# Strengths with the activations moving, pool up and queries in three passes, modulation turned in eight products

**Profiler page.** One profiled execution on the slowest core, in us unless ns is written; L12 is line 12 of the kernel. 1 busy time (PEld: TensorE's weight loads), 2 busy tenths in 40 slices (PEclk: granted clock), 3 DMA queues, 4 the chain that ended last, 5 costly groups with the idle time before them and its releaser, 6 DMA issues.

```text
span 2826.3 us, 38688 instructions
## 1 busy us (share of the span) xinstructions
PE 2727.7 (97%) x13847; PEld 2254.0 (80%) x13847; DVE 1516.2 (54%) x2832; ACT 948.7 (34%) x1654; POOL 733.9 (26%) x646
## 2 busy tenths in 40 slices
PE   7999989999999999999999999999999999999998
PEld 6888677787855788888888889999999978755576
DVE  5752145544459956666322224888888732244544
ACT  4433122223221333333322223333333432344543
POOL 4000032223200013333100004877774200023313
PEclk9999979999999999999999999999999999799999
DMA  4222201102222334454444447999999523411131
GB/s 175 91 95 96 75 30 46 46 16 69 96 82 68 116 123 169 163 219 181 182 145 145 145 166 248 375 368 365 365 359 363 205 89 118 136 34 34 45 120 52
DMA packets 153934, 424.93 MB, mean 150 GB/s; under 512 B 17024, under 2 KB 58112, under 8 KB 152672
## 3 DMA queue, kind: packets, MB, share of 16 engines
q1 hardware_dynamic: 129120, 324.68, 33.1%
q0 software_dynamic: 23264, 69.81, 6.6%
q10 hardware_dynamic: 1440, 29.02, 2.6%
HBM read 355.81 MB, written 65.01 MB: 149 GB/s over the span
## 4 chain that ended last, share of the span: by engine, by line
PE 89%; DVE 6%; ACT 2%; issue 2%; POOL 0%; DMA 0%; DVEq 0%; SPq 0%; ACTq 0%; POOLq 0%
PE ps L1748 88%; PE ps L2236 1%; DVE pick L1468 1%; ACT work L1069 0%; PE ps L1911 0%; DVE ring_lo L1404 0%; DMA acts<-dram_x_in 0%; POOL acts L661 0%; DVE work L1303 0%; DVE work L1423 0%; DVE work L1415 0%; DVE ring_lo L1690 0%; DVE acts L1578 0%; DVE work L1417 0%; DVE acts L1303 0%
## 5 line engine op out<-in xcount | busy, mean ns | idle before, releaser
L1748 PE MATMUL ps<-x_hi,down_hi 128*128 128x512 f32 x1024 | 403.7, 394 | 4.2 <-DVE ring_lo L1404 4.2
L1748 PE MATMUL ps<-x_lo,down_hi 128*128 128x512 f32 x1024 | 398.8, 389 | 0.0
L1748 PE MATMUL ps<-x_hi,ring_lo 128*128 128x512 f32 x1024 | 398.6, 389 | 0.0
L1404 DVE TENSOR_TENSOR ring_lo<-ring,down_hi 128x1024 fp32r<-128x1024 f32 x128 | 156.7, 1224 | 416.4 <-ACT down_hi L892 416.4
L1748 PE MATMUL ps<-work 128*128 128x128 f32 (+9 forms) x2168 | 337.6, 303 | 9.5 <-DVE work L1333 2.9
L1748 PE MATMUL ps<-act_hi,up_hi 128*128 128x384 f32 x1024 | 342.7, 335 | 0.0
L1748 PE MATMUL ps<-act_hi,up_lo 128*128 128x384 f32 x1024 | 342.1, 334 | 0.0
L1748 PE MATMUL ps<-act_lo,up_hi 128*128 128x384 f32 x1024 | 342.1, 334 | 0.0
L1748 PEld LDWEIGHTS ps<-work 128*128 128x128 f32 (+2 forms) x2168 | 273.1, 186 | 77.4 <-issue 41.1
L892 ACT ACTIVATE down_hi<-ring 128x1024 fp32r<-128x1024 f32 x128 | 135.8, 1061 | 531.8 <-PE ps L1748 531.7
L1748 PE MATMUL ps<-xn_lo,w_hi 128*128 128x512 f32 x752 | 299.0, 398 | 0.0
(11 more groups left out here) (370 smaller groups left out, 4430.3 us busy)
## 6 DMA issues: line engine op xcount, KB each, us to landing
ring<-dram_stream SPq DMA_DIRECT2D x433, 512.0 KB, 3.3
hidden<-acts SPq DMA_DIRECT2D x128, 256.0 KB, 2.5
gate_matrix<-work ACTq DMA_DIRECT2D x6, 4096.0 KB, 12.8
work<-hidden SPq DMA_DIRECT2D x32, 768.0 KB, 6.7
work<-gate_matrix SPq DMA_DIRECT2D x32, 768.0 KB, 11.3
mix_gates<-work SPq DMA_DIRECT2D x16, 256.0 KB, 3.9
work<-mix_gates SPq DMA_DIRECT2D x8, 512.0 KB, 8.0
acts<-dram_x_in SPq DMA_DIRECT2D x4, 512.0 KB, 6.0
```

The source lines that it names most:

```text
L1404: v.tensor_tensor(RING_LO[:, a % RING, :], ring[:, a % RING, :], DH[:, a % 2, :].bitcast(f32), ALU.subtract)\
L1748: return nc.tensor.matmul(o, lhsT, rhs, start=start, stop=stop, skip_group_check=True)
```

**Timings so far.**

| | us |
|---|---|
| median of 3 runs | 2820.81 |
| lowest, highest | 2820.69, 2822.92 |
| profiled execution, its own time | 2828.11 |
| its span, first to last instruction | 2826.3 |
| TensorE busy in the span | 2727.7 (97%) |
| VectorE, ScalarE, GpSimd busy | 1516.2, 948.7, 733.9 |

**Task.**

```python
proj = xn @ w_in[l]
xa, qkv, z, beta_logit, a_logit, gate_a, gate_b = jnp.split(proj, SPLIT_POINTS, axis=-1)
y_a = pool_mixer(xa, pool_w[l], pool_scale[l]) @ w_pool_up[l]
y_b = deltanet_branch(qkv, z, beta_logit, a_logit, ...) @ w_dn_up[l]
merged = jax.nn.sigmoid(gate_a) * y_a + jax.nn.sigmoid(gate_b) * y_b
h = h + merged @ w_mix_out[l]
# in the delta branch: write strength and log decay, per token and head
beta = jax.nn.sigmoid(beta_logit); g = -jnp.exp(a_log) * jax.nn.softplus(a_logit + dt_bias)
# in the expert layer, per head
q = (x @ w_query)                       # 1024 x 2048
v1, i1 = lax.top_k(s1, 16); v2, i2 = lax.top_k(s2, 16)   # scores against 128 keys a half
top_score, pos = lax.top_k(cand_score, 16)               # of sums of v1 and v2
# in the second layer
mod = c @ w_ada[l] + b_ada[l]; shift, scale, gate = jnp.split(mod, 3, axis=-1)
```

**Patch.** The pool's up projection becomes a three-pass one: ScalarE writes the scaled pool output as high part `XA_HI`, VectorE the low part `XA_LO` from PSUM, and stream tiles 52 to 55 get high and low parts like those before them. The strengths move ahead of it and are computed the other way round: their weights stay in the array (16 columns of it), the activations move, 24 products of 512 columns into 16 rows. ScalarE copies the rows out, and four transposes bring tokens to partitions, behind the first up tile. The small steps and the gating of the up projection (`gated_pool`) are interleaved. The 24 products that turn the modulation become eight, which read three rows of 65 at once with three columns of the unit matrix. The 16 query tiles become three-pass ones; high parts go to `DH` and, for tile 2, to a buffer of its own, and low parts are made three tiles ahead. The picks leave the query loop: they are done in halves of two token tiles, between the low parts of hidden tiles 3 to 12, and the token loop starts at hidden tile 24 in place of 16 (`TOKEN_TILE`), with six rounds of eight after it in place of seven.

```diff
-        ADA_PART, ADA_BANK = (0, 32, 64), (4, 5, 6)
+        ADA_PART, ADA_BANK = (0, 32, 64), 4
...
+        IN_TILES, DN_TILES, Q_TILES, IN2_TILES, OUT_TILES = 56, 16, 16, 41, 16
...
+        TOKEN_TILE = 24
+        def query_tile(t):
+            return W_NEXTQ if t == 2 else DH[:, t % 2, :]
...
-                nc.scalar.activation(XA[:, g, 16:], ps[:, 4 + g, :], ACT.Copy,
+                nc.scalar.activation(XA_HI[:, g, :], ps[:, 4 + g, :], ACT.Copy,
                                      scale=param("pool_scale")[:, g:g + 1]).then_inc(yt_ready, 1)
+            act.wait_ge(ba_done, 1)
+            nc.scalar.activation(BA_ROWS, ps[0:16, 4, :], ACT.Copy).then_inc(ba_a, 1)
+            tile_high(0, 54, W_HI1)
             act.wait_ge(ba_v, 1)
-            logits = ps[:, 4, 0:64].rearrange("p (c n) -> p c n", c=TT)
+            logits = ps[:, 5, 0:64].rearrange("p (c n) -> p c n", c=TT)
             nc.scalar.activation(beta, logits[:, :, 0:8], ACT.Sigmoid).then_inc(ba_a, 1)
             act.wait_ge(ba_v, 1)
             link(nc.scalar.activation(sp_a, sp_a, ACT.Exp, scale=-1.0))
             nc.scalar.activation(sp_b, sp_a, ACT.Ln, bias=1.0).then_inc(ba_a, 1)
+            tile_high(0, 55, W_HI1)
...
+            def query_high(t):
+                n = nq + t
+                act.wait_ge(w_loaded[n % RING], 16 * (n // RING + 1))
+                if t >= 3:
+                    act.wait_ge(tile_done, n - 1)
+                nc.scalar.activation(query_tile(t), ring[:, n % RING, :], ACT.Copy).then_inc(tile_hi, 1)
...
+                for q in {13: (0,), 14: (1, 2)}.get(t, ()):
+                    query_high(q)
...
+                    if 1 <= hz < 14:
+                        query_high(hz + 2)
+                    elif hz >= 14:
+                        high_down(hz - 14)
...
+            for t in range(30, 54):
                 tile_low(0, t, W_HI1)
-            for d in range(KT):
-                dve.wait_ge(tile_done, 53 + d // 2)
-                v.tensor_tensor(GT[:, d, :], GT[:, d, :], ps[:, d % 4, :], ALU.mult).then_inc(bank_free[d % 4], 1)
-            dve.wait_ge(ba_done, 1)
-            logits = ps[:, 4, 0:64].rearrange("p (c n) -> p c n", c=TT)
+            for g in range(4):
+                dve.wait_ge(yt_ready, g + 1)
+                v.scalar_tensor_tensor(XA_LO[:, g, :], ps[:, 4 + g, :], param("pool_scale")[:, g:g + 1],
+                                       XA_HI[:, g, :].bitcast(f32), ALU.mult, ALU.subtract).then_inc(ba_lo, 1)
+            def gated_pool(u):
+                dve.wait_ge(tile_done, 53 + u)
+                for d in (2 * u, 2 * u + 1):
+                    v.tensor_tensor(GT[:, d, :], GT[:, d, :], ps[:, d % 4, :], ALU.mult).then_inc(bank_free[d % 4], 1)
+            tile_low(0, 54, W_HI1)
+            gated_pool(0)
...
+            dve.wait_ge(ba_done, 2)
+            logits = ps[:, 5, 0:64].rearrange("p (c n) -> p c n", c=TT)
             link(v.tensor_tensor(a_in, logits[:, :, 8:16], over(param("dt_bias"), 1, TT), ALU.add))
             v.scalar_tensor_tensor(sp_a, a_in, -1.0, a_in, ALU.mult, ALU.max).then_inc(ba_v, 1)
-            dve.wait_ge(ba_a, 2)
+            gated_pool(1)
+            dve.wait_ge(ba_a, 3)
             link(v.scalar_tensor_tensor(sp_b, a_in, 0.0, sp_b, ALU.max, ALU.add))
             v.scalar_tensor_tensor(g_log, sp_b, -1.0, over(ea, 1, TT), ALU.mult, ALU.mult).then_inc(ba_v, 1)
+            tile_low(0, 55, W_HI1)
+            gated_pool(2)
             dve.wait_ge(gc_done, 1)
-            v.tensor_copy(gc.rearrange("p c h -> p (c h)"), ps[:, 5, 0:TT * 8]).then_inc(ba_v, 1)
-            dve.wait_ge(ba_a, 3)
+            v.tensor_copy(gc.rearrange("p c h -> p (c h)"), ps[:, 6, 0:TT * 8]).then_inc(ba_v, 1)
+            dve.wait_ge(ba_a, 4)
             v.scalar_tensor_tensor(nbeg, beta, -1.0, egc, ALU.mult, ALU.mult).then_inc(gc_ready, 1)
+            gated_pool(3)
             dve.wait_ge(gc_ready, 1)
...
             dve.wait_ge(ada_turned, 1)
-            for bank, a, b in zip(ADA_BANK, (0, 8, 16), (8, 16, 24)):
-                last = v.tensor_tensor(mod[:, a:b], ps[:, bank, a:b], param("b_ada")[:, a:b], ALU.add)
...
+                for q in {5: (0,), 6: (1, 2)}.get(d, ()):
+                    query_low(q)
...
+            for k in range(KT + 1):
+                if k < KT:
+                    scaled(k, XT, XN, w_ffn).then_inc(norm_part, 1)
+                if k:
+                    dve.wait_ge(x_hi, k)
+                    v.tensor_tensor(XL[:, k - 1, :], XN[:, k - 1, :], XH[:, k - 1, :].bitcast(f32), ALU.subtract)\
+                        .then_inc(x_lo, 1)
...
+            def half_pick(n):
+                h, cs = n // 2, range(2) if n % 2 == 0 else range(2, TT)
+                if n % 2 == 0:
+                    dve.wait_ge(cand_ready, h + 1)
+                top16([CAND[:, c, 0:112] for c in cs], [CAND2[:, c, 0:112] for c in cs],
+                      [TOP[:, c, h, :] for c in cs], [posu[:, c, h, :] for c in cs], cand_used)
             for q in range(16):
+                if q < 13:
+                    query_low(q + 3)
+                elif q < 15:
+                    low_down(q - 13)
                 dve.wait_ge(sc_ready, q + 1)
                 top16([SC[:, q % 2, c, :] for c in range(TT)], [SC2[:, c, :] for c in range(TT)],
                       [V1[:, c, q, :] for c in range(TT)], [i1u[:, c, q, :] for c in range(TT)], topk_done)
-                if q % 2 == 0 and q:
-                    pick(q // 2 - 1)
-                if q in (12, 13, 14):
-                    low_down(q - 12)
-            low_down(3)
-            pick(7)
-            low_down(4)
-            dve.wait_ge(cand_used, 8)
+            low_down(2)
+            for n in range(16):
+                half_pick(n)
+                if n % 3:
+                    low_down(3 + n // 3 * 2 + n % 3 - 1)
+            dve.wait_ge(cand_used, 16)
             dve.wait_ge(topk_done, 16)
...
+            pe.wait_ge(ba_lo, 2)
+            for k in range(KT):
+                ks = slice(k * 16, (k + 1) * 16)
+                last = three(ps[0:16, 4, :], BA_HI[:, ks], BA_LO[:, ks], X_HI1[:, k, :], X_LO[:, k, :], k == 0, k == KT - 1)
+            last.then_inc(ba_done, 1)
+            def pool_up(u):
+                n, m = STREAM["pool_up"] + u, 52 + 2 * u
+                pe.wait_ge(tile_lo, SPLIT_BEFORE[0] + n + 1)
+                for o in range(2):
+                    pe.wait_ge(bank_free[(m + o) % 4], (m + o) // 4)
+                    for k in range(4):
+                        pe.wait_ge(ba_lo, k + 2)
+                        ks = slice(o * 512 + k * P, o * 512 + (k + 1) * P)
+                        last = three(ps[:, (m + o) % 4, :], W_HI1[:, n % 2, ks], RING_LO[:, n % RING, ks], XA_HI[:, k, :],
+                                     XA_LO[:, k, :], k == 0, k == 3)
+                last.then_inc(tile_done, 1)
+            pool_up(0)
+            pe.wait_ge(ba_a, 1)
             for c in range(TT):
-                cs = slice(c * P, (c + 1) * P)
-                for k in range(KT):
-                    ks = slice(k * 16, (k + 1) * 16)
-                    last = three(ps[:, 4, c * 16:(c + 1) * 16], X_HI1[:, k, cs], X_LO[:, k, cs], BA_HI[:, ks],
-                                 BA_LO[:, ks], k == 0, k == KT - 1)
+                last = nc.tensor.transpose(ps[:, 5, c * 16:(c + 1) * 16], BA_ROWS[:, c * P:(c + 1) * P], ident[0:16, 0:16])
             last.then_inc(ba_done, 1)
+            pool_up(1)
+            pool_up(2)
             pe.wait_ge(ba_v, 2)
-            mm(ps[:, 5, 0:TT * 8], upper, g_log.rearrange("p c h -> p (c h)")).then_inc(gc_done, 1)
+            mm(ps[:, 6, 0:TT * 8], upper, g_log.rearrange("p c h -> p (c h)")).then_inc(gc_done, 1)
+            pool_up(3)
             pe.wait_ge(gc_ready, 1)
...
-            for t in range(24):
-                p0 = ADA_PART[t // 8]
-                last = mm(ps[:, ADA_BANK[t // 8], t:t + 1], ADA_ROWS[p0:p0 + 1, (t % 8) * P:(t % 8 + 1) * P], ones[p0:p0 + 1, 0:1])
+            for j in range(KT):
+                last = mm(ps[:, ADA_BANK, 3 * j:3 * j + 3], ADA_ROWS[0:65, j * P:(j + 1) * P], ident[0:65, 0:65:32])
             last.then_inc(ada_turned, 1)
...
+            nq = STREAM["query"]
             for k in range(KT):
-                pe.wait_ge(norm_part, KT + k + 1)
+                pe.wait_ge(x_lo, k + 1)
+                ks = slice(k * P, (k + 1) * P)
                 for o in range(2):
-                    w = weights(STREAM["query"] + o) if k == 0 else ring[:, (STREAM["query"] + o) % RING, :]
-                    last = mm(ps[:, o, :], w[:, k * P:(k + 1) * P], XN[:, k, :], k == 0, k == KT - 1)
+                    if k == 0:
+                        pe.wait_ge(tile_lo, SPLIT_BEFORE[nq] + o + 1)
+                    last = three(ps[:, o, :], query_tile(o)[:, ks], RING_LO[:, (nq + o) % RING, ks], XH[:, k, :], XL[:, k, :],
+                                 k == 0, k == KT - 1)
                     if k == KT - 1:
```

(10 more changed lines are left out.)

105 lines of the change are left out of this document (46 added, 59 removed).

**Predicted.** TensorE's own work, nearly nine tenths of the span, was taken as the bound. Pool stage 24.2, modulation 4.4 and queries with picks 18.5 sum to 47.1 us: 2773.7 from the median of 2820.8, range 2767 to 2787.

**After the run.** New time over old: 0.9843, so faster.

The changed kernel took 2775.99 us (median of 4 runs, 2770.57 to 2780.21) beside 2821.86 us for the kernel before: a ratio of 0.9843, interval 0.9827 to 0.9860, so 1.6% faster. The forecast was 2773.7. The profiled execution is the longest of the four, 2780.2 us with a span of 2778.4; before, it was 2828.1 with 2826.3. That is 47.9 us less, where 47.1 were forecast. Between the medians it is 45.9 us here, and 52.6 in a second measurement of both kernels (2821.15 and 2768.55), so the times alone confirm the forecast only to a few microseconds.

What follows compares the result with a forecast made beforehand.

Steps and rivals of the forecast that it cites:

- A: Pool's up projection, decay and strengths, up to the delta stage's first transposes: 24.2 us gained, bounds 21.3 to 26.1.
- A, the sums: Delta stage's first sums start at 345.2 in place of 366.51, which is 21.3 us.
- chain late in A: Rival in the pool stage: one link is late, the chain's 6.6 us stay exposed; gain 17.6, total 2780; chance 0.10.
- A, the clock: Delta stage's start: sums at full clock, first spread at half; spreads end at 355.6 in place of 379.83.
- B: Modulation turned by eight three-column products: 3.0 us from the records, 1.4 from the clock behind; 4.4 us, bounds 2.5 and 4.6.
- the slower side: Rival: query stage at 1.2 GHz, 12.1 us a tile in place of 7.76, about 35 us slower, 2856; chance 0.02.
- C, the pair: First two query tiles: start 1.3 us later, take 12.7 us up to 13.5, end at 815.1 for 817.3; 2.2 us gained.
- C, the tiles: Other 14 query tiles: 6.42 us each in place of 7.76, 18.8 us gained.
- VectorE the bound: Rival: query tiles limited by VectorE at 7.2 us, hidden-stage waits 16 us; total gain 30, 2791 us; chance 0.10.
- C, the picks: Picks moved into the hidden stage: TensorE's waits 9.5 us in place of 7.0, 2.5 us lost.
- The lock: Hidden-stage picks: VectorE and GpSimd share an exclusive port lock; without it waits 5.3 us in place of 9.5, 4.2 faster.

**Why the prediction was right, point by point.**

- *A, the sums.* Forecast 345.2, measured 345.4 to 346.9: the step with the strengths (5.6 us, 315.18 to 320.82; 5.5 forecast), the up tiles and the last gating (1.42 us of waiting, 1.6 allowed) holds. The chain beside it kept to its times: tile 55's high part was done at 334.8 (335.0), and TensorE never waited for it, so the rival "chain late in A" is out.
- *A, the clock.* The term was 2.9 us (24.2 less 21.3). The transposes moved by 23.35 us in the first trace and by 22.6 in the mean of seven, the sums by 20.6, so the clock's term is 2.0. The mechanism is as written: a low clock at the first spread, full again within the second. Two sizes were off, by half a microsecond each in the mean. From the sums to the first spread I gave 5.0 us; five of the seven traces need 5.2, but in two the clock falls during the first group of sums and it is 6.3. From the first spread to the transposes I gave 5.4; it is 5.8 to 6.2, since the clock comes back later. The reason that I gave for the low clock, a thin stretch before 350, is not in the earlier trace rows: what they show at 0.50 is 350 to 360, mostly full of the short strength products. That the clock would be low at the first spread was a guess that came true.
- *B.* Forecast 4.4, measured 4.5, with the clock's part as written. Elsewhere I took the low clock at 748 for the trace of a pause, as an argument for the slower side; there is no pause there, and with the 48 short records put back it returns.
- *C, the pair.* Forecast 2.2 us, measured 1.6: the norm's extra step is 1.41 us (1.3 forecast), and the pair takes 13.54 us to the scores, the upper end of what I had: its first record still lasts 0.76 us and those of the full clock 0.39.
- *C, the tiles.* 6.35 us against 6.42: 19.8 us gained in place of 18.8 (from the first scores to hidden tile 0, 110.48 us before and 90.71 after). "VectorE the bound" (7.2 us a tile) is out, though VectorE has only 0.3 us a tile left: with the half picks in the loop it was the bound at once.
- *C, the picks.* Forecast 2.5 us lost, measured 3.9 (152.32 less 43.5 and 104.88). Of the single waits, those at tiles 2 and 3 were smaller (1.41 and 0.51 against 1.9 and 0.7), those at 5 and 9 near (1.2 against 1.4) and the one at 13 as forecast (2.5). The rest is in what the waits listed do not hold. Counted as time over 5.44 us a tile, without the turns of the rank operations, the stage has 10.3 us after, where I had 9.5: a tile behind a wait takes some 0.15 more than 5.44. And it has 6.4 us before, where I had 7.0: the turns take 6.0 us and not 5.6, and the first token product stands at 1032.57, not at 1032.79. The three tiles behind the decode take 5.95 us in both kernels, so they are no part of the loss.
- *The lock.* The handovers took 0.98 us behind a low part and 1.27 without, as priced, and GpSimd's operation 1.46 and 0.62. Moving the low parts away shows the cause. The section "Who interferes with whom" of the Trainium skill's page "SBUF — State Buffer" says that of such a pair the one that issues second waits for the first to end. The trace agrees in which of the two pays: the low part starts first, at 911.67, and keeps its 1.21 us; GpSimd's operation starts at 911.89 and ends 0.47 us behind the low part's end. Alone it takes 0.62 us, so that it stood still all the time of the low part is not shown.
- *The slower side.* The clock was 1.00 through the query stage, so that rival had nothing.

The sum of the terms, 47.1, met 46.6 at the second layer's spread in the first trace (45.0 in the second) and 47.9 at the end; the errors (0.9 less in A, 0.6 less in the pair, 1.0 more in the tiles, 1.4 less in the picks, and 1.3 more in parts for which I had no term) partly cancelled. Of those 1.3 us, some 0.5 lie between the transposes and the modulation, and 0.8 behind the first token product, where the token loop has a round less. That the total is nearer than its terms is chance. So is the fit of the median: one measurement gave 45.9 us between the medians and the other 52.6. And 0.2% (5.6 us) is too fine a limit for telling a change of this kernel: the two medians of the changed kernel lie 7.4 us apart, single executions of one kernel up to 17.
